# Reordering small work around one TensorE stream in a two-block transformer kernel: unit copies on ScalarE, sums on VectorE, four places for gates, and the order of fetches

## The chip, the cores and the metric

The kernel runs on one core of one Trainium2 chip. The metric is the device time of one execution in microseconds (us), as the median of several runs. TensorE is PE in the rows, its weight loads PEld, VectorE DVE, ScalarE ACT, GpSimd POOL, and SyncE, which only issues DMAs, SP.

## The reference

Two blocks work on one sequence of 256 tokens with 1024 features, everything in float32. Cut to what matters here, the first block is:

```python
u = modulate(rmsnorm(h, g_ff1), sh1, sc1)
h = h + 0.5 * gt1 * swiglu(u, w1_gate, w1_up, w1_down)          # 2816 wide
u = modulate(rmsnorm(h, g_mix), sh2, sc2)
q, k, va, xm, op, ga, gb = split(u @ w_in)                      # 7 x 1024 columns
ya = diff_attention(q, k, va)                                   # 8 heads
xc = silu(causal_conv(xm, conv_w, conv_b))                      # width 4
yb = mlstm_chunkwise(xc @ w_mq, xc @ w_mk, xm @ w_mv, gates)    # 4 heads
merged = sigmoid(ga) * (ya @ w_proj_a) + sigmoid(gb) * (yb @ w_proj_b)
h = h + gt2 * (merged @ w_out)
u = modulate(rmsnorm(h, g_ff2), sh3, sc3)
h = h + 0.5 * gt3 * swiglu(u, w2_gate, w2_up, w2_down)          # 2816 wide
```

The shifts, scales and gates (sh, sc, gt) are columns of `silu(c) @ w_ada`. The second block has a gated delta-rule layer and a sparse attention layer; of these only a table of biases, copied 128 times into DRAM, matters here.

## The kernel before

Every engine has its own program, a Python function (`tensor`, `vector`, `scalar`, `gpsimd`, `sync`) in which the order of the work is written out by hand. An engine works its list strictly in order. Waits are on semaphores; `pe.at("7", "p1", ...)` is the value that TensorE's semaphore has when that product is done.

Weights are fetched by SP into the ring `W`, four slots of 2 MB each: a fetch waits until the product that read the slot's last content has closed it, and everything behind it in SP's list waits too. Beside them SP fetches pieces of `w_ada` (`fetch_chunk`, 512 KB each) into the ring `AR` of four buffers; VectorE turns each piece into a column of `mods` (`v_ada_chunks`), which gives its buffer back.

The large products are done in a seven-product form (Strassen's, in Winograd's variant). For the units of the list `U7` (xm 1, va 0, va 1, then ga, gb, op, pa, pb in two halves each) one unit is this. TensorE makes products p1 and p2, then p6, p5 (`t_u7_first`), then p7, p3, p4 (`t_u7_second`), each of 16 instructions. Products accumulate in the same PSUM bank, and ScalarE must copy a bank out between them: `s1` after p1 and before p6, `u2` after p6 and before p7, `s5` after p5 and before p3, `u3` after p7 and before p4, and at last `c21`. VectorE makes the sums of weights: t1 and t2 (`v_t7_12`, needed by p6 and p5), t3 (needed by p7), t4 (needed by p4), and combines the copies (`v_u7_c1`, `v_u7_c22`).

A loop over steps j = 0 to 31 (37 on VectorE) interleaves the units with the rest of the layer. Unit 0 (xm 1) has p1 to p5 in step 2 and p7 to p4 in step 3; steps 4 to 7 have units 1 and 2 and the products `t_ml_qk`, whose weights `mqk` are fetched when the slot of xm 0 is closed; steps 8 to 15 have q and k; from step 16 on an even step has the first part of a unit and an odd step the second, so step 18 has the first part of unit 4 (ga 1) and step 19 its second. Beside them lie the heads of the differential attention: `s_da_exp` (exponentials, ScalarE), `v_da_scores` and `v_da_weights` (VectorE), and those of the mLSTM: `v_ml_scores` (VectorE), `s_ml_weights` (exponentials), `s_ml_mix`. `v_xc` makes two channels of the causal convolution: their sums on VectorE, the tanh on ScalarE (`s_conv`), and the silu on VectorE.

In `scalar`, the copy `s1` of a unit stands at the end of the step:

```python
                if 1 <= j < 3:
                    s_conv(e, "xc", 2 * j - 2)
                    s_conv(e, "xc", 2 * j - 1)
...
                if 12 <= j < 20:
                    s_da_exp(e, j - 12)
...
                        s_u7_s1(e, i, first7(e, i))
```

The second feed-forward (f2) begins with four half-sized gates (`t_gate`: columns 0 and 1, token halves 0 and 1). They take their PSUM banks in turn from the ring `L` of three banks, so that the fourth needs the bank that the first had; `v_gate` on VectorE gives it back, and `v_su` stands ahead of it there. Ten blocks in the seven-product form follow (`t_gu`, `s_gu`, `v_t`, `v_gu`), in pairs of banks from `Q`. `s_silu_c2` makes the second block's condition vector with two tanh on ScalarE, each with a partner on VectorE.

## Time and profile before

| | before |
|---|---|
| median of 3 runs | 1197.99 us (1197.72 to 1201.65) |
| time of the profiled execution | 1200.79 us |
| its span in the profile | 1199.0 us |
| TensorE busy | 1172.9 us, 98% |
| TensorE weight loads busy | 1082.5 us, 90% |
| VectorE busy | 735.8 us, 61% |
| ScalarE busy | 351.7 us, 29% |
| GpSimd busy | 82.9 us, 7% |
| data moved by DMA | 241.78 MB, mean 202 GB/s |

A row of the timeline is one run of like instructions: its start in us from the beginning of the span, its length in us, engine, line, operation, output and inputs, count, and in brackets the idle time of the engine ahead of it and what ended it. All instructions are recorded at the helper's line (L189 is every matmul, L195 every activation), so a row is told by its tiles and its time. Matmul rows overlap their successor by some 0.17 us. Times of the profile belong to one execution, 2.8 us slower than the median.

### The profile page before, as it was taken

To read this page: it belongs to the slowest core of one execution; us is meant where nothing else is said; L and a number is where in the kernel's file an instruction comes from. 1 tells how busy PE (TensorE), PEld (TensorE's weight loads), DVE (VectorE), ACT (ScalarE), POOL (GpSimd) and SP (SyncE) were. 2 spreads that over 40 slices of the span, in tenths; PEclk is the share of its full clock that TensorE was granted. 3 is DMA by queue.
4 is the path that set the end of the run, shared out by engine and by line. 5 is a ranking of instruction groups with operands and counts; after the bars stand their busy time and mean duration, and the time that the engine had idled before them with its cause. 6 is when DMAs were issued, how large, how long until landed. Compare 5 with 4: busy or idle time off the path is not lost.

```text
span 1199.0 us, 21314 instructions
## 1 busy us (share of the span) xinstructions
PE 1172.9 (98%) x8862; PEld 1082.5 (90%) x8862; DVE 735.8 (61%) x1658; ACT 351.7 (29%) x996; POOL 82.9 (7%) x104
## 2 busy tenths in 40 slices
PE   9999999979999899999899999999999999999997
PEld 7889999978878899999899999997888998887887
DVE  4458888575138667882798878657754331167642
ACT  2111210232124455311312120245224431046542
POOL 0000000100012000012100000220002110000111
PEclk9999999989999899999999999999999999999999
DMA  9969957952465534578499966756333543542311
GB/s 343 356 211 311 313 157 247 357 206 93 167 225 147 195 129 169 204 271 300 135 365 310 302 238 210 272 180 242 96 109 141 198 153 113 176 131 81 108 70 36
DMA packets 164272, 241.78 MB, mean 202 GB/s; under 512 B 14033, under 2 KB 112559, under 8 KB 164176
## 3 DMA queue, kind: packets, MB, share of 16 engines
q1 hardware_dynamic: 156256, 230.45, 57.0%
q10 hardware_dynamic: 6784, 5.74, 1.6%
q0 software_dynamic: 1136, 4.22, 1.1%
q8 instruction: 70, 1.15, 0.4%
q14 instruction: 26, 0.21, 0.1%
HBM read 236.82 MB, written 4.62 MB: 201 GB/s over the span
## 4 chain that ended last, share of the span: by engine, by line
PE 85%; DVE 8%; ACT 3%; DMA 2%; issue 1%; POOL 0%; DVEq 0%; ACTq 0%
PE ps L189 83%; DVE arena L198 2%; PE ps L192 2%; DVE tmps L204 1%; DMA slots<-in_w_down 1%; ACT U L195 1%; ACT arena L195 1%; DVE x L198 1%; ACT tmps L195 1%; DVE arena L207 1%; DMA bias_row<-rows 0%; DVE rstd L216 0%; DMA arena<-bias_row 0%; DVE slots L198 0%; DVE slots L207 0%
## 5 line engine op out<-in xcount | busy, mean ns | idle before, releaser
L189 PE MATMUL ps<-U,slots 128*128 128x128 f32 (+2 forms) x2800 | 479.2, 330 | 2.1 <-DVE arena L198 1.4
L189 PEld LDWEIGHTS ps<-U,slots 128*128 128x128 f32 (+1 forms) x2800 | 419.7, 190 | 43.3 <-issue 4.7
L189 PE MATMUL ps<-arena,slots 128*128 128x128 f32 (+1 forms) x1776 | 237.8, 294 | 0.6 <-DMA slots<-in_w_down 0.6
L189 PEld LDWEIGHTS ps<-arena,slots 128*128 128x128 f32 x1776 | 225.4, 192 | 9.5 <-DMA slots<-in_w_down 0.8
L195 ACT ACTIVATE tmps<-ps 128x256 f32<-128x256 f32 (+2 forms) x151 | 57.3, 382 | 349.6 <-PE ps L189 327.6
L207 DVE CUSTOM_DVE_ANT_0 arena<-arena,tmpA 128x1024 f32<-128x1024 f32 x96 | 116.5, 1254 | 21.5 <-DMA arena<-in_w_adaT 21.1
L195 ACT ACTIVATE arena<-ps 128x256 f32<-128x256 f32 (+3 forms) x150 | 59.5, 415 | 170.6 <-PE ps L189 166.5
L189 PE MATMUL ps<-arena 128*128 128x128 f32 (+7 forms) x940 | 101.9, 287 | 1.0 <-DVE arena L198 1.0
L189 PEld LDWEIGHTS ps<-arena 128*128 128x128 f32 (+2 forms) x940 | 92.5, 181 | 9.8 <-issue 4.2
L189 PE MATMUL ps<-ABT,arena 128*128 128x128 f32 (+5 forms) x752 | 81.9, 271 | 1.3 <-ACT tmps L195 1.3
L189 PEld LDWEIGHTS ps<-ABT,arena 128*128 128x128 f32 (+3 forms) x752 | 72.5, 174 | 2.3 <-DVE tmpA L204 1.5
L189 PE MATMUL ps<-x 128*128 128x128 f32 (+1 forms) x384 | 53.1, 301 | 10.1 <-ACT arena L195 10.1
L189 PEld LDWEIGHTS ps<-x 128*128 128x128 f32 x384 | 50.7, 208 | 11.5 <-DVE arena L204 6.7
L198 DVE TENSOR_TENSOR arena<-slots,arena 128x1024 f32<-128x1024 f32 (+1 forms) x44 | 58.6, 1331 | 0.6
L195 ACT ACTIVATE arena<-arena,st 128x128 f32<-128x128 f32 (+2 forms) x128 | 48.5, 405 | 35.2 <-DVE st L201 35.2
L189 PE MATMUL ps<-tmpA,slots 128*128 128x128 f32 x432 | 52.6, 275 | 0.0
L189 PEld LDWEIGHTS ps<-tmpA,slots 128*128 128x128 f32 x432 | 50.4, 192 | 0.0
L204 DVE SCALAR_TENSOR_TENSOR tmps<-arena,hw,tmps 128x256 f32<-128x256 f32 x96 | 46.5, 485 | 3.4
L189 PE MATMUL ps<-U,arena 128*128 128x128 f32 (+1 forms) x320 | 46.3, 296 | 0.0
L198 DVE TENSOR_TENSOR slots<-slots 128x1024 f32<-128x1024 f32 (+1 forms) x35 | 45.1, 1289 | 0.4
L195 ACT ACTIVATE U<-U,mods,sm 128x128 f32<-128x128 f32 (+1 forms) x72 | 30.3, 493 | 46.3 <-DVE sm L204 32.2
L189 PEld LDWEIGHTS ps<-U,arena 128*128 128x128 f32 x320 | 42.0, 192 | 1.7
(199 smaller groups left out, 1140.7 us busy)
## 6 DMA issues: line engine op xcount, KB each, us to landing
slots<-in_w_in SPq DMA_DIRECT2D x14, 2048.0 KB, 10.1
slots<-in_w_down SPq DMA_DIRECT2D x16, 1408.0 KB, 9.7
slots<-in_w_gate SPq DMA_DIRECT2D x18, 1024.0 KB, 8.3
slots<-in_w_up SPq DMA_DIRECT2D x18, 1024.0 KB, 11.1
arena<-in_w_adaT SPq DMA_DIRECT2D x36, 512.0 KB, 6.0
arena<-in_ada_w1T SPq DMA_DIRECT2D x24, 512.0 KB, 7.0
slots<-in_a_in_w SPq DMA_DIRECT2D x6, 2048.0 KB, 9.8
slots<-in_b_in_w SPq DMA_DIRECT2D x12, 1024.0 KB, 5.5
```

The lines of the kernel that those rows point to most:

```text
L189: return Nothing() if self.e is None else self.e.matmul(*a, **k)
L192: return Nothing() if self.e is None else self.e.transpose(*a, **k)
L195: return Nothing() if self.e is None else self.e.activation(*a, **k)
L198: return Nothing() if self.e is None else self.e.tensor_tensor(*a, **k)
L204: return Nothing() if self.e is None else self.e.scalar_tensor_tensor(out=o, in0=i0, scalar=s, in1=i1, op0=op0, op1=op1)
L207: return Nothing() if self.e is None else self.e.tensor_tensor_reduce(*a)
```

## The change

- `scalar`: in the steps of the loop, `s1` and `u3` now stand ahead of the tanh of the convolution, of `s_ml_weights` and of `s_da_exp`; `s1` of unit 0 stands in step 1, ahead of the first tanh; `s_ml_mix` stays ahead of `u3`. The tanh of the later channels come in steps 3, 4 and 5. Ahead of f2's blocks, `s_silu_c2` comes behind the first block's `s1`, which waits for less.
- `vector`: the sums of unit 1 (t1, t2) stand between the first and the second pair of channels, its t3 behind them; the last pair of channels comes behind the sums of unit 2. Of the 20 pieces of `w_ada` in the first feed-forward's last stage, the last group has 8 in place of 6 and the one ahead of it 4 in place of 6; three of the eight come behind a residual.
- `tensor`: f2's four gates take their banks from a ring of four (bank 3, 0, 1, 2).
- `sync`: f2's weights of block b+2 are asked for ahead of block b's pieces.
- `gpsimd`: the two DMAs that write the biases 128 times into DRAM (`p_bias_rows`, 1.5 MB each) are issued when unit 0's p1 is done, and not behind the sum of squares n3.

```diff
@@ -434,10 +434,10 @@
             fetch("f2 gu", 1)
             e.wait_ge(*pe.at("7", "p3", "pb", 1))
             for b in range(11):
+                if b < 9:
+                    fetch("f2 gu", b + 2)
                 for g, c in CHUNKS["f2"].get(b, ()):
                     fetch_chunk(g, c)
-                if b < 9:
-                    fetch("f2 gu", b + 2)
             for p in range(4):
                 fetch("f2 dn", 2 * p)
                 fetch("f2 dn", 2 * p + 1)
@@ -490,7 +490,7 @@
                 CHUNKS[f][b] = [(g0 + i // 4, i % 4) for i in range(n, n + m)]
                 n += m
 
-        DCHUNKS = [[(8 + n // 4, n % 4) for n in range(*r)] for r in ((0, 4), (4, 8), (8, 14), (14, 20))]
+        DCHUNKS = [[(8 + n // 4, n % 4) for n in range(*r)] for r in ((0, 4), (4, 8), (8, 12), (12, 20))]
 
         def v_ada_chunks(e, chunks):
 
@@ -943,9 +943,11 @@
 
         actT = arena[:, 0:22 * T].rearrange("p (c t) -> p c t", t=T)
 
+        G2 = ring(*[banks[i][:, :] for i in (3, 0, 1, 2)])
+
         def gu_ring(f, c):
 
-            return L if f == "f2" or c < 3 or c > 7 else S if c < 5 else X
+            return G2 if f == "f2" else L if c < 3 or c > 7 else S if c < 5 else X
 
         def gu_of(f, b):
 
@@ -956,7 +958,7 @@
         def t_gate(e, f, c, tag, half=None, side=False):
 
             (g_, u_), j = gu_of(f, c // 2), c % 2
-            ps, free = L.open(f, "gu", c, half)
+            ps, free = gu_ring(f, c).open(f, "gu", c, half)
             for w in free:
                 e.wait_ge(*w)
             e.wait_ge(*arrived(f + " gu", c // 2))
@@ -3259,15 +3261,18 @@
             t_linear(e, "wo", 2, GA, mg, half=1)
             t_sums_half(e, "n3", 0)
             t_linear(e, "wo", 3, GA, mg, half=1)
+            for x in free_of(S3, 0):
+                e.wait_ge(*x)
             t_gate(e, "f2", 0, "n3", 0, side=True)
             t_sums_half(e, "n3", 1)
-            t_gate(e, "f2", 1, "n3", 0)
-            t_gate(e, "f2", 0, "n3", 1, side=True)
-            t_gate(e, "f2", 1, "n3", 1)
+            for n, (c, half) in enumerate(((1, 0), (0, 1), (1, 1))):
+                for x in free_of(L, (0, 1, 2)[n]):
+                    e.wait_ge(*x)
+                t_gate(e, "f2", c, "n3", half, side=n == 1)
             for x in free_of(X):
                 e.wait_ge(*x)
             t_gu(e, "f2", 1)
-            for x in free_of(L):
+            for x in free_of(G2):
                 e.wait_ge(*x)
             for b in range(2, 11):
                 t_gu(e, "f2", b)
@@ -3495,8 +3500,9 @@
                 if p == 1:
                     v_scale(e, "n2", V("g_mix"), 32)
                 v_dn(e, "f1", p, sm[:, 96:104], "n1")
-            v_ada_chunks(e, DCHUNKS[3])
+            v_ada_chunks(e, DCHUNKS[3][:5])
             v_residual(e, "f1 dn", 3, sm[:, 96:104], "n1", 0)
+            v_ada_chunks(e, DCHUNKS[3][5:])
             v_root(e, "n2", 0)
             v_normed(e, "n2", 0)
             v_residual(e, "f1 dn", 3, sm[:, 96:104], "n1", 1)
@@ -3519,10 +3525,8 @@
                     if j == 36:
                         v_gated_b(e, 1, 0)
                     v_u7_c22(e, i)
-                if 1 <= j < 3:
-                    v_xc(e, j - 1)
-                if 4 <= j < 6:
-                    v_xc(e, j - 2)
+                if j in (1, 4):
+                    v_xc(e, j // 2)
                 if 5 <= j < 9:
                     v_ml_v(e, j - 5)
                 if j == 12:
@@ -3564,10 +3568,15 @@
                     i = (j - 2) // 2 if j < 8 else (j - 10) // 2
                     if j % 2 == 0:
                         v_t7_4(e, i)
-                    elif i < 12:
-                        if j != 7:
+                        if j == 2:
+                            v_t7_12(e, 1)
+                            v_xc(e, 1)
+                    elif i < 12 and j != 7:
+                        if j != 3:
                             v_t7_12(e, i + 1)
-                            v_t7_3(e, i + 1)
+                        v_t7_3(e, i + 1)
+                        if j == 5:
+                            v_xc(e, 3)
                 if j == 14:
                     v_t7_12(e, 3)
                     v_t7_3(e, 3)
@@ -3734,7 +3743,9 @@
         def s_gu_blocks(e, f, b0, first):
 
             for b in range(b0, 11):
-                s_gu(e, f, b, first if b == b0 else ())
+                s_gu(e, f, b, first[b - b0] if b < b0 + 2 else ())
+                if (f, b) == ("f2", 1):
+                    s_silu_c2(e)
                 if b > b0:
                     s_gu_tanh(e, f, b - 1)
                 s_gu_rest(e, f, b, free_of(TC) if b < b0 + 2 else ())
@@ -3758,7 +3769,7 @@
                     s_lambda(e)
                 if c == 9:
                     s_lambda_out(e)
-            s_gu_blocks(e, "f1", 5, [dve.at("lam"), s_rows.at("row")])
+            s_gu_blocks(e, "f1", 5, ([dve.at("lam"), s_rows.at("row")], []))
             s_squares_early(e, "n2")
             for half in range(2):
                 s_root(e, "n2", half)
@@ -3771,6 +3782,8 @@
             for j in range(32):
                 if 9 <= j < 17:
                     s_raw(e, ("q", "k")[(j - 9) % 2], (j - 9) // 2)
+                if j == 1:
+                    s_u7_s1(e, 0)
                 if 2 <= j < 10 and j % 2 == 0 or j >= 16 and j % 2 == 0:
                     i = (j - 2) // 2 if j < 10 else (j - 10) // 2
                     if j not in (2, 16):
@@ -3778,18 +3791,26 @@
                 elif 2 <= j < 8 or j >= 17:
                     i = (j - 2) // 2 if j < 8 else (j - 10) // 2
                     s_u7_mid(e, i)
-                if 1 <= j < 3:
-                    s_conv(e, "xc", 2 * j - 2)
-                    s_conv(e, "xc", 2 * j - 1)
-                if 4 <= j < 6:
-                    s_conv(e, "xc", 2 * j - 4)
-                    s_conv(e, "xc", 2 * j - 3)
                 if 15 <= j < 23:
                     s_da_mix(e, j - 15)
                 if 14 <= j < 22:
                     s_da_turn(e, j - 14)
                 if 4 <= j < 8:
                     s_ml_qk(e, j - 4)
+                if j >= 19 and j % 2 and j < 26:
+                    s_ml_mix(e, (j - 18) // 2)
+                if 2 <= j < 8 or j >= 16:
+                    i = (j - 2) // 2 if j < 8 else (j - 10) // 2
+                    if j % 2:
+                        s_u7_u3(e, i)
+                    elif j > 2:
+                        s_u7_s1(e, i, first7(e, i))
+                        if j >= 18 and U7[i - 1][0] in ("ga", "gb", "op"):
+                            s_u7_tanh(e, i - 1)
+                if j in (1, 3, 4, 5):
+                    c = (None, 0, None, 2, 4, 6)[j]
+                    s_conv(e, "xc", c)
+                    s_conv(e, "xc", c + 1)
                 if j in (9, 10):
                     e.wait_ge(*pe.at("mv", 3))
                     s_ml_turn(e, 2 * j - 18)
@@ -3803,7 +3824,8 @@
                 if 9 <= j < 17:
                     s_turned(e, ("q", "k")[(j - 9) % 2], (j - 9) // 2)
                 if 18 <= j < 26:
-                    (s_ml_mix if j % 2 else s_ml_weights)(e, (j - 18) // 2)
+                    if j % 2 == 0:
+                        s_ml_weights(e, (j - 18) // 2)
                     s_skip(e, j - 18)
                 if 12 <= j < 20:
                     s_da_exp(e, j - 12)
@@ -3814,14 +3836,6 @@
                 if 26 <= j < 28:
                     s_da_norm(e, 2 * j - 52)
                     s_da_norm(e, 2 * j - 51)
-                if 2 <= j < 8 or j >= 16:
-                    i = (j - 2) // 2 if j < 8 else (j - 10) // 2
-                    if j % 2:
-                        s_u7_u3(e, i)
-                    else:
-                        s_u7_s1(e, i, first7(e, i))
-                        if j >= 18 and U7[i - 1][0] in ("ga", "gb", "op"):
-                            s_u7_tanh(e, i - 1)
             for i in (11, 12):
                 s_u7_out(e, i - 1)
                 s_u7_s1(e, i)
@@ -3835,8 +3849,7 @@
             for half in range(2):
                 s_gate(e, "f2", 0, half)
                 s_gate(e, "f2", 1, half)
-            s_silu_c2(e)
-            s_gu_blocks(e, "f2", 1, [pool.at("mg", 1, 1), dve.at("cr", 1, 1)])
+            s_gu_blocks(e, "f2", 1, ([pool.at("mg", 1, 1)], [dve.at("cr", 1, 1)]))
             e.wait_ge(*pe.at("f2", "p4", 10))
             e.dma_start(ABT[:, :, :].rearrange("p i n -> p (i n)")[:, 0:64], a["lvls"]).then_inc(*s_in["lvl"].up("lvl"))
             s_squares_early(e, "n4")
@@ -3958,6 +3971,8 @@
         def gpsimd(e):
             p_bias(e)
             p_squares(e, "n2")
+            e.wait_ge(*pe.at("7", "p1", "xm", 1))
+            p_bias_rows(e)
             for pair in range(4):
                 p_rotate(e, "q", pair)
                 p_rotate(e, "k", pair)
@@ -3973,7 +3988,6 @@
             e.wait_ge(*dve.at("mod", 17))
             load_c(e, 1)
             p_squares(e, "n3")
-            p_bias_rows(e)
             p_squares(e, "n4")
             p_blocks(e)
             p_final(e)
```

## Rows read from the trace of the kernel before

**Rows 1.** The page, busy time of each engine:

```profile
PE 1172.9 (98%) x8862; PEld 1082.5 (90%) x8862; DVE 735.8 (61%) x1658; ACT 351.7 (29%) x996; POOL 82.9 (7%) x104
```

**Rows 2.** Timeline of TensorE, the rows with waits, and warm ones beside them:

```profile
219.85 12.55 PE L189 MATMUL ps<-arena,slots 128*128 128x128 f32 x110 [0.65 <-DMA slots<-in_w_down]
...
262.13 5.41 PE L189 MATMUL ps<-x 128*128 128x128 f32 x32 [6.51 <-ACT arena L195]
...
391.63 3.84 PE L189 MATMUL ps<-x 128*128 128x128 f32 x32 [0.64 <-ACT arena L195]
...
413.02 6.70 PE L189 MATMUL ps<-x 128*128 128x128 f32 x32 [2.99 <-ACT arena L195]
...
428.24 2.05 PE L189 MATMUL ps<-U,slots 128*128 128x128 f32 x16 [0.73 <-ACT rstd L195]
...
436.00 3.74 PE L189 MATMUL ps<-x 128*128 128x128 f32 x32
...
440.57 1.47 PE L189 MATMUL ps<-arena,ABT 128*128 128x257 f32 x6
...
585.60 7.41 PE L189 MATMUL ps<-U,slots 128*128 128x128 f32 x64 [1.38 <-DVE arena L198]
594.32 3.81 PE L189 MATMUL ps<-ABT,arena 128*128 128x128 f32 x32 [1.32 <-ACT tmps L195]
```

**Rows 3.** Windows: stretch, length, busy time by engine, granted clock, DMA share, GB/s:

```profile
259.00:265.00 6.00, 2.87 (x13) 2.90 (x14) 4.05 (x8) 1.11 (x3) 0.00 (x0) 0.50 0.14 44
413.00:419.00 6.00, 5.98 (x28) 6.00 (x29) 0.40 (x2) 1.35 (x2) 0.00 (x0) 0.50 0.86 308
253.00:260.00 7.00, 2.62 (x24) 2.43 (x22) 6.50 (x16) 2.02 (x4) 0.00 (x0) 0.90 0.95 300
578.00:584.00 6.00, 6.00 (x56) 6.00 (x54) 3.58 (x8) 4.91 (x11) 0.00 (x0) 1.00 0.83 262
```

**Rows 4.** Timeline of ScalarE, the copies that the waits ended on:

```profile
252.49 1.28 ACT L195 ACT_TABLE_LOAD   x1
...
261.62 0.37 ACT L195 ACTIVATE arena<-ps 128x256 f32<-128x256 f32 x1
...
409.66 0.80 ACT L195 ACTIVATE tmps<-tmps,gates 128x256 f32<-128x256 f32 x2 [4.59 <-DVE tmps L198]
...
412.52 0.36 ACT L195 ACTIVATE arena<-ps 128x256 f32<-128x256 f32 x1
...
593.79 0.38 ACT L195 ACTIVATE tmps<-ps 128x256 f32<-128x256 f32 x1 [0.76 <-DVE tmpA L204]
```

**Rows 5.** Timeline of VectorE, the sums and results that TensorE and ScalarE meet:

```profile
233.06 0.95 DVE L216 RECIPROCAL rstd<-rstd 128x128 f32<-128x128 f32 x1 [3.43 <-ACT rstd L195]
...
250.33 1.23 DVE L198 TENSOR_TENSOR x<-slots,x 128x1024 f32<-128x1024 f32 x1
...
256.50 0.99 DVE L204 SCALAR_TENSOR_TENSOR arena<-tmps 128x256 f32<-128x256 f32 x2
...
401.25 1.23 DVE L198 TENSOR_TENSOR x<-slots,x 128x1024 f32<-128x1024 f32 x1
...
421.60 0.29 DVE L207 CUSTOM_DVE_ANT_0 arena<-ps,cst 128x128 f32<-128x128 f32 x1 [8.20 <-PE ps L189]
...
434.01 0.56 DVE L204 SCALAR_TENSOR_TENSOR ABT<-ps,tmps 128x384 f32<-128x384 f32 x1 [0.93 <-ACT tmps L195]
...
587.23 1.23 DVE L198 TENSOR_TENSOR arena<-slots,arena 128x1024 f32<-128x1024 f32 x1
```

**Rows 6.** Timeline of the DMA issues on SP and on GpSimd:

```profile
206.38 1.62 SPq L225 DMA_DIRECT2D slots<-in_w_down  x2
...
576.47 0.95 POOL L225 DMA_DIRECT2D bias_rows<-bias_row  x1
584.75 0.90 POOL L225 DMA_DIRECT2D bias_rows<-bias_row  x1 [7.33 <-ACT tmps L195]
...
597.83 0.43 SPq L225 DMA_DIRECT2D slots<-in_w_gate  x1
```

## The prediction

> **What bounds the kernel now.** I read the page's busy times first: TensorE is busy 98% of the span, no other engine over 61% [rows 1]. So only what lets TensorE stand still, or run slowly, can move the end. Then I read TensorE's timeline for its waits. The change touches seven of them [rows 2]: 0.65 us for a down weight at 219.85, 6.51 us at 262.13, 0.64 at 391.63, 2.99 at 413.02, 0.73 at 428.24, 1.38 at 585.60 and 1.32 at 594.32. That is 14.22 us. Then I asked the windows for the granted clock. It is 0.50 (1.2 GHz in place of 2.4) from 259 to 265 and from 413 to 419 us [rows 3], right behind the two long waits. So 32 instructions take 5.41 and 6.70 us there, where the same form takes 3.74 warm [rows 2]: another 1.67 and 2.96 us, 4.63 together. All in all 18.85 us hang on these places. Last I read ScalarE's, VectorE's and SP's rows around each place, to see which of the things that TensorE needs came last, and which would come last then.
>
> **First unit (262.13).** TensorE ends p1 and p2 at 262.13 − 6.51 = 255.62. p6 needs t2 and the copy s1. t2 was there at 251.56 [rows 5]. s1 ran at 261.62 [rows 4], though p1 had ended a product earlier than p2: two warm products, 32 instructions, take 3.74 us, less the 0.17 by which a row overlaps the next one, so one takes 1.79 [rows 2], and p1 was done at 253.83. ScalarE had four convolution tanh ahead of s1 and waited for VectorE's sums in each. With s1 in step 1 the copy is over at 254.2 (0.37 long), 1.4 us before p6 wants it. The wait goes, and the cold clock with it: 6.51 + 1.67 = 8.18.
>
> What is late next? p7 needs t3 (VectorE made it right behind t2, so by 252.8) and u2, and nothing stands ahead of u2 now but the tanh of two channels, whose sums end at 256.5 [rows 5]; u2's product p6 ends at 257.4. p4 needs t4 and u3. VectorE makes t4 behind the first pair of channels, at 258.7, and p4 starts at 255.62 + 4 × 1.79 = 262.8. Then come t1 and t2 of unit 1, which wait for p6 and p5 of unit 0 (257.4, 259.2): done by 261.1. TensorE wants them only after p4, the first `t_ml_qk` and p1, p2, about 271. The second pair of channels moves from 262 to 266 and is wanted by the second `t_ml_qk` at 275; the others are shifted as TensorE is. I cost these moves at nothing; what hides them are margins of 4 us for t4 and of 9 and more for the others. Were VectorE's queue later than that, each us beyond would be paid.
>
> One cost moves with it: ScalarE loads the table for the tanh in 1.28 us, at 252.49 before [rows 4], when TensorE still had p1 to do. Now the load comes behind s1 and ends at 255.5. The first tanh is over at 255.9; VectorE meets it at 256.50, when its second sum is done [rows 5]. So this is hidden too, by 0.6 us.
>
> **The biases' DMAs.** They leave f2's start, where nothing waited for them, and come to 253.8 us on GpSimd, where nothing else is queued before 326. There they meet mqk. Times are now those of before less 0.65, as TensorE comes that much earlier (next part). mqk moved from 253 to 260 at a share of 0.95: 6.66 us of all DMA engines. One bias DMA moved between 578 and 584 at 0.83: 4.99 us [rows 3]. It was issued at 576.47 and the second at 584.75 [rows 6], so the first would be moving from about 254.9. If they share evenly, both are through at 252.7 + 6.66 + 4.99 = 264.4. TensorE now wants mqk when p4 ends, at 254.97 + 5 × 1.79 = 263.9. So I put 0.5 us on the path. Bounds: nothing, if mqk's packets go first (259.4); and, if both bias DMAs went ahead, another 5.0 us, plus up to 2.96 for a clock that falls again, 8.5 in all. I take the value near the lower end, as the second DMA is issued 8.28 us after the first, when mqk is all but there. The Trainium skill (DMA: Bandwidth & Descriptors, Queues, rings and completion order) says that a DMA engine takes turns between the queues that have work for it, packet by packet. That rule speaks against the change: it denies mqk the right of way. By it the sum is 18.35, by the lower bound 18.85, and the case with both bias DMAs ahead is all but ruled out. No row of before shows SP's queue and the biases' at work together.
>
> **Down weights (219.85).** SP asked for the last two down blocks at 206.38 [rows 6], behind the 13th and 14th piece, which waited for VectorE. With four pieces in that group they are asked for when the 12th is, some 9 us earlier, so the 0.65 goes. The eight pieces of the last group are eaten by VectorE at about 1.15 us each, five of them ahead of the residual (TensorE's product is done near 226), three behind, over by 231, while it waited for ScalarE's root until 233.06 anyway, 3.43 us long [rows 5]. Nothing to pay.
>
> **Step 16, 18 and 19.** At 391.63 and 413.02 s1 again came last. In step 18 ScalarE waited until 409.66 for VectorE to run the mLSTM's exponentials, then ran four exponentials of the attention, and s1 at 412.52 [rows 4]. p1 ended at 413.02 − 2.99 − 1.79 = 408.24; t2 was there at 402.5 [rows 5]. Ahead of them, s1 and the tanh of the unit before (1.06 us) are over by 409.7, when those exponentials begin as before: the move costs nothing. Gone are 2.99 + 2.96, and 0.64 in step 16. The 0.73 at 428.24 was u3 behind four exponentials; ahead of them it is copied before p3 ends. Next late: at step 19 TensorE waits 0.8 us for VectorE to empty a score bank, now as before; VectorE had stood idle for 8.20 us ahead of those scores [rows 5] and TensorE comes 5.95 earlier, so 2.2 us are left. In steps 20 to 24 `s_ml_weights` moves behind s1 and a tanh: in step 20 s1 ends at 434.8, the tanh at 435.9, the exponentials at 436.7, VectorE's product of them at 437.3 in place of 434.6 [rows 5]. TensorE reads it at 440.57 [rows 2]. The cover is 3.3 us, and 6 if the move had cost nothing.
> Sum: 0.64 + 5.95 + 0.73 = 7.32.
>
> **f2's start.** The fourth gate waited 1.38 us for the bank of the first, which VectorE gave back at 585.5. In a ring of four it has its own. Then p6 waited 1.32 us for s1 at 593.79 [rows 4], behind the two tanh of `s_silu_c2`. Now TensorE runs on from 584.22: gate to 587.8, p1 to 589.6, s1 by 590.0, p2 to 591.4, and t2 is there at 588.5 [rows 5]. `s_silu_c2`'s second tanh ends at 593.0, u2 is wanted at 594.9. Sum: 2.70.
>
> **Fetches of f2.** SP asked for f2's fourth weight block at 597.83 [rows 6], behind pieces that waited for VectorE; it will at 572.5, when its slot is free. TensorE never waited there, so no gain; it is cover for the 2.70, and the pieces themselves are asked for in the same rhythm.
>
> **Sum.** 0.65 + 8.18 + 7.32 + 2.70 = 18.85, less 0.5: 18.35. The profiled execution took 1200.79 (span 1199.0), and would take 1182.4 (span 1180.7). Its time is 2.80 over the median, so the median would be 1197.99 − 18.35 = 1179.6.
>
> **Rivals.**
> (a) The order moves the waits only in part: some 4 to 10 us come back, as VectorE or a DMA is late next: mqk late by its upper bound is 8.0 more, `s_ml_weights` 1 to 2 us beyond its cover in each of three steps 3 to 6. For it: TensorE's other needs were never tested this early. Against: the margins above. Time 1183 to 1190.
> (b) The clock falls all the same behind what small waits remain (0.8 us, and 0.5 for mqk): 2 to 3 us once or twice, 1182 to 1186. Against: before, waits of 1.38 and 1.32 us stood 7 us apart with full clock.
> (c) No change within 0.3%: the two long waits remain. That needs s1 not to be what TensorE waited for; but t2 was there 4 and 7 us before. 3 in 100.
> (d) Slower: f2's pieces come behind 2 MB weight blocks, where the DMA share is high, and VectorE waits for a piece with the block's combination queued behind it, so TensorE finds its banks closed. It decides when a piece is over 3 us late in each of the nine blocks; 3 us × 9 = 27, less 18.85: 1206. Against: only the first order changes, and from then on pieces and weights alternate as before. 3 in 100.
>
> **How the numbers follow.** Forecast 1179.6, chance 0.74 with its own range of 1177 to 1183; (b) 0.08; (a) 0.12; (c) 0.03; (d) 0.03. Low end: 1176.8, should the waits of 0.8, 0.5 and the like shrink too. High end: 1186, which takes in (b) and the nearer part of (a). A measurement of this kernel tells 0.3%, 3.6 us, from no change. Faster by more: 0.94, within: 0.03, slower: 0.03.
>
> **What would show it.** TensorE's timeline without waits over 1 us from 219 to 600; the clock at 1.00 throughout; s1 of unit 0 right behind the copies of xm; a short wait for mqk, or none, ahead of the first `t_ml_qk`; the fourth gate with no wait. Wrong would be: a wait on VectorE near 265, 275 or in steps 21, 23; a wait on a DMA of 2 us or more; a clock of 0.50 anywhere past 20 us.

## The result, and the profile after

The changed kernel takes 1185.67 us, median of four runs (1184.41 to 1185.74). The kernel before took 1197.86 beside it (four runs, 1197.33 to 1201.65). The ratio is 0.9889, with a 95% interval from 0.9868 to 0.991: about 1.1% faster, small but clear of the noise. The forecast was 1179.6 and its range 1176.8 to 1186.0: the time lies inside by 0.3 us, and 6.1 us above the forecast.

| | before | after |
|---|---|---|
| median, us | 1197.86 | 1185.67 |
| profiled execution, us | 1200.79 | 1185.74 |
| its span, us | 1199.0 | 1183.9 |
| mean granted clock | 0.994 | 0.998 |

The two profiled executions are 15.05 us apart where 18.35 were predicted. The other 3 us of the miss lie between the medians and the profiled executions; the last experiment takes that up.

The page of the changed kernel, busy time by engine. It answers to [rows 1]:

```profile
PE 1167.5 (99%) x8862; PEld 1078.0 (91%) x8862; DVE 737.2 (62%) x1658; ACT 351.4 (30%) x996; POOL 85.3 (7%) x104
```

TensorE has the same 8862 instructions as in [rows 1] and is busy 5.4 us less: most of that is the clock's part (1.67 + 2.96 from [rows 2]). The windows of the changed kernel, with the columns of [rows 3], over p6 and p5 of the first unit and of step 18:

```profile
254.00:260.00 6.00, 6.00 (x56) 6.00 (x55) 5.51 (x9) 2.17 (x5) 0.10 (x1) 1.00 1.08 378
400.00:406.00 6.00, 6.00 (x56) 5.62 (x55) 3.42 (x7) 5.15 (x20) 0.57 (x1) 1.00 1.05 391
```

The granted clock is 1.00 where it was 0.50. Now TensorE's timeline of the changed kernel, the rows that answer to [rows 2] and the new waits:

```profile
216.40 14.90 PE L189 MATMUL ps<-arena,slots 128*128 128x128 f32 x132
...
254.47 3.74 PE L189 MATMUL ps<-x 128*128 128x128 f32 x32
...
264.47 3.72 PE L189 MATMUL ps<-arena,slots 128*128 128x256 f32 x16 [0.90 <-DMA slots<-in_w_mk]
...
382.67 3.74 PE L189 MATMUL ps<-x 128*128 128x128 f32 x32
...
400.59 3.74 PE L189 MATMUL ps<-x 128*128 128x128 f32 x32
...
411.95 1.95 PE L189 MATMUL ps<-U,slots 128*128 128x128 f32 x16
...
480.31 3.84 PE L189 MATMUL ps<-x 128*128 128x128 f32 x32
...
507.32 3.84 PE L189 MATMUL ps<-x 128*128 128x128 f32 x32 [0.41 <-DVE x L198]
...
575.90 3.74 PE L189 MATMUL ps<-ABT,arena 128*128 128x128 f32 x32
...
593.59 2.02 PE L189 MATMUL ps<-ABT,slots 128*128 128x128 f32 x16 [1.45 <-ACT tmps L195]
...
1034.28 1.71 PE L189 MATMUL ps<-arena 64*128 64x256 f32 x16 [1.47 <-DVE arena L222]
```

All seven waits of [rows 2] are gone. There are new ones: 0.90 for mqk, some small ones near 480 and 507, 1.45 at 593.59, and 1.47 at 1034.28, a place that the change does not touch. To see what each is worth I took the start of the same instruction in both traces and followed how far the changed kernel is ahead:

| stretch | ahead at its end, us | gained | predicted |
|---|---|---|---|
| up to 169 us | 0.19 | 0.19 | 0 |
| down weights, to 231 | 1.09 | 0.90 | 0.65 |
| first unit (267.38 against 258.04) | 9.34 | 8.25 | 8.18 |
| mqk, to 308 | 8.17 | -1.17 | -0.5 |
| steps 16 to 20, to 451 | 16.38 | 8.21 | 7.32 |
| steps 22 on and the blocks behind, to 561 | 15.30 | -1.08 | 0 |
| f2's start, to 704 | 16.81 | 1.51 | 2.70 |
| a wait of 1.24 at 816 (1.05 before) | 16.61 | -0.20 | 0 |
| the attention's scores, 1034, to the end | 15.06 | -1.55 | 0 |

The stretches that the change aimed at gave what was predicted or more, except f2's start. What is missing was given back at four places: 1.17, 1.08, 1.55, and 1.2 of f2's start. (At f2's start both waits of before were gone: the lead grew by 3.20 us until 590, and 1.69 of that was lost again at 593.59.)

### The profile page after: what moved, and what is told of

Same layout as the page of the kernel before. It is cut to its first block, busy times and chain, and to the rows that moved or that the text cites. A ratio compares the mean times of both kernels' runs of the same rounds, so it can differ in the third digit from the quotient of the medians.

```text
span 1183.9 us, 21320 instructions
## 1 busy us (share of the span) xinstructions
PE 1167.5 (99%) x8862; PEld 1078.0 (91%) x8862; DVE 737.2 (62%) x1658; ACT 351.4 (30%) x996; POOL 85.3 (7%) x104
## 3 DMA queue, kind: packets, MB, share of 16 engines
q8 instruction: 70, 1.15, 0.4%
## 4 chain that ended last, share of the span: by engine, by line
PE 85%; DVE 8%; DMA 3%; ACT 2%; issue 1%; POOL 0%; DVEq 0%; SPq 0%; ACTq 0%
PE ps L189 83%; DVE arena L198 3%; PE ps L192 2%; DMA slots<-in_w_mk 1%; DVE x L198 1%; DVE tmps L204 1%; ACT U L195 1%; DVE arena L207 1%; DMA slots<-in_w_proj_b 1%; ACT tmps L195 1%; DVE slots L198 0%; DMA bias_row<-rows 0%; DVE arena L204 0%; DVE slots L207 0%; ACT arena L195 0%
## 5 line engine op out<-in xcount | busy, mean ns | idle before, releaser
L189 PE MATMUL ps<-x 128*128 128x128 f32 (+1 forms) x384 | 48.5, 284 | 0.6 <-DVE x L198 0.4
L189 PEld LDWEIGHTS ps<-x 128*128 128x128 f32 x384 | 46.3, 192 | 1.8 <-DVE x L198 0.9
```

What stands on the lines that cost most here:

```text
L189: return Nothing() if self.e is None else self.e.matmul(*a, **k)
```

## Experiments: the four places where time was given back

Each of the first four kernels is the changed kernel with one thing mended. They ran on one chip, where the kernel before took 1200.59 (seven runs, 1197.01 to 1202.33). A single mend is about 0.1%, less than these intervals can tell from one another, so their verdicts come from TensorE's timeline. "Ahead" below is always measured against the changed kernel's own profiled execution, from a shared instruction ahead of the place to one behind it. The changed kernel was timed only in the first group, and the kernel before had medians of 1197.86 there and of 1199.85 to 1200.59 in the three groups behind it. So where a median is set against 1185.67 below, up to 2.7 us of it can be the group, and the trace decides.

**A ring's phase.** TensorE's banks are handed out in turn, and f2's gates opened four banks of the ring of three before the change. In a ring of their own they no longer do, so every later tile that comes from the ring of three sits one bank further.

```
             for b in range(2, 11):
                 t_gu(e, "f2", b)
+            _, free = L.open("skipped")
+            L.close(free, "skipped")
             t_downs(e, "f2", "n4")
```

> The changed kernel, with one more open and close of the ring of three banks behind f2's blocks, so that the down projection starts one bank further on. The trace of the changed kernel shows a new wait of 1.47 us of TensorE for a bank late in the program (at 1034.28 us), where the trace of before shows none. Theory: the ring of four took four opens out of the ring of three, and 4 is 1 more than 3, so from f2 on every later tile sits in another bank; at the gate ahead of the attention's scores the bank asked for was last used by z 1 and not z 0, whose VectorE result comes later. Then the extra open puts every tile back where it was before: the wait of 1.47 goes, nothing is added elsewhere, and the time is 1.5 us below the changed kernel's (about 1184.2). Rival: the wait is VectorE's lateness itself (its queue stands later relative to TensorE since f2), the bank is chance; then a wait of 1 to 1.5 us stays within 20 us of the place and the time stays at 1185.7.

It took 1183.94 us (four runs, 1182.3 to 1185.04), ratio 0.9867 with an interval of 0.9844 to 0.9889. TensorE's timeline of this kernel, at the attention's scores:

```profile
1033.58 1.71 PE L189 MATMUL ps<-arena 64*128 64x256 f32 x16
```

The wait of 1.47 is gone, and nothing like it stands elsewhere: between 965 and 1034 us 1.55 us are gained (0.85 behind, then 0.70 ahead). VectorE's timeline at the place, first of the changed kernel, then of this one:

```profile
1033.53 0.69 DVE L204 SCALAR_TENSOR_TENSOR arena<-tmps,ps 128x512 f32<-128x512 f32 x1 [6.22 <-ACT tmps L195]
1034.17 0.18 DVE L222 MEMSET arena<- 128x25 f32 x4
```
```profile
1034.38 0.69 DVE L204 SCALAR_TENSOR_TENSOR arena<-tmps,ps 128x512 f32<-128x512 f32 x1 [6.22 <-ACT tmps L195]
```

In the changed kernel TensorE starts the scores at 1034.28, behind z 1's result, which VectorE makes from 1033.53 to 1034.22. In this one it starts at 1033.58, 0.8 us before VectorE even begins that same result (1034.38): its bank is that of z 0, emptied 6.9 us earlier. VectorE was no earlier relative to TensorE's products; the bank was another. The theory holds, the rival (VectorE late in itself) does not. The other traces agree: every kernel with the ring of four and no extra open waits 1.47 us here, and every kernel with the old phase (the kernel before twice, this one, the gates on the ring of three, all four mends) has no wait and gains 1.54. The wait at 817 went from 1.24 to 1.55 here. It lies between 0.99 and 1.67 in the profiles of this study, those of the kernel before among them (1.05, 1.14). VectorE waits there for a small row to come back by DMA (2.29 us in the changed kernel's timeline). So I take the -0.20 of the table for scatter.

**One piece too many ahead of c22.**

```
-  ("f2", 18, {0: 3, 1: 4, 2: 3, 3: 3, ...
+  ("f2", 18, {0: 3, 1: 3, 2: 4, 3: 3, ...
```

> The changed kernel, with three weight pieces of the modulation in f2's block 1 and four in block 2, in place of four and three. The changed kernel's trace shows 1.45 us of wait of TensorE at 593.59 us for ScalarE. Theory: in block 2 ScalarE copies s1, then the tanh of block 1, then u2, and that tanh waits for VectorE's c22 of block 1, which stands behind four pieces at about 1.15 us each; with one piece fewer c22 comes 1.15 us earlier and the wait falls to about 0.3, 1.1 us off the time (1184.6). A part may come back one block later, behind the fourth piece of block 2. Rival: VectorE's c22 waits for something else (a piece's DMA, TensorE's product), and the wait keeps over 1.2 us.

It took 1184.6 us (1184.38 to 1184.94), ratio 0.9873 (0.9853 to 0.9894). TensorE at the place and ScalarE's tanh of block 1:

```profile
592.82 2.02 PE L189 MATMUL ps<-ABT,slots 128*128 128x128 f32 x16 [0.30 <-ACT tmps L195]
```
```profile
591.78 0.63 ACT L195 ACTIVATE tmps<-tmps 128x512 f32<-128x512 f32 x1 [4.13 <-DVE tmps L198]
```

In the changed kernel, that tanh and the copy u2 behind it on ScalarE, and VectorE's last piece and c22 ahead of them:

```profile
592.55 0.63 ACT L195 ACTIVATE tmps<-tmps 128x512 f32<-128x512 f32 x1 [5.29 <-DVE tmps L198]
593.08 0.64 ACT L195 ACTIVATE tmps<-ps 128x256 f32<-128x256 f32 x2
```
```profile
590.35 1.22 DVE L207 CUSTOM_DVE_ANT_0 arena<-arena,tmpA 128x1024 f32<-128x1024 f32 x1
...
591.49 0.69 DVE L198 TENSOR_TENSOR tmps<-ps,tmps 128x512 f32<-128x512 f32 x1
592.09 0.42 DVE L198 TENSOR_TENSOR tmps<-tmps,rstd 128x256 f32<-128x256 f32 x1
```

Read backwards: the product p7 of block 2 wants the copy u2 (593.08). u2 stands behind the tanh of block 1 on ScalarE, and that waited 5.29 us for VectorE's c22, which stands behind four pieces of 1.15 us each. With three, the wait is 0.30, and 1.15 us stay gained to 704 (0.38 behind, then 0.77 ahead). So the fourth piece of block 2 cost nothing.

**ScalarE's even steps from 20 on.** Here s1 and the tanh of the unit before go behind the weights, the exponentials and the roots again, in the even steps from 20 on only. The lines taken out and put back:

```
-                    elif j > 2:
+                    elif 2 < j < 20:
                         s_u7_s1(e, i, first7(e, i))
...
                     s_da_norm(e, 2 * j - 51)
+                if j >= 20 and j % 2 == 0:
+                    i = (j - 10) // 2
+                    s_u7_s1(e, i, first7(e, i))
+                    if U7[i - 1][0] in ("ga", "gb", "op"):
+                        s_u7_tanh(e, i - 1)
```

> The changed kernel, but in the even steps from 20 on ScalarE takes its old order: the mLSTM weights, the skip, the exponentials and roots first, then the copy s1 and the unit before's tanh. Steps 16 and 18 and the odd steps keep the new order. Theory: the new order in these steps bought nothing, since TensorE waited for no s1 there, and it makes VectorE's products of the scores 4.0 us late and puts table loads ahead of the roots, which makes the block's end late: 0.39 us of waits near 480 and 0.41 with part of the lead at 507, about 1.0 us together. Then TensorE's lead over the kernel before grows from 16.4 us at 467 and keeps to 523 (now 15.4 there), and the time falls by 1.0 us (1184.7). Rival: in the old order s1 comes last again now that TensorE is 16 us ahead of its old time, and waits of 0.5 us or more show up in steps 20 to 30; then the time is the same or higher.

It took 1184.71 us (1183.25 to 1185.32), ratio 0.9872 (0.9851 to 0.9894). From 451 to 561 us it gains 1.08 us on the changed kernel, all that the table shows lost, and no wait for s1 comes back. The five profiles with the old order in these steps (both of the kernel before among them) gain 1.08 or 1.09 here; the others that keep the new order differ from the changed kernel's by -0.13 to +0.37. Two places in the timelines show why. VectorE's product of the last score weights, then its root's reciprocal, in the changed kernel:

```profile
452.19 0.56 DVE L204 SCALAR_TENSOR_TENSOR ABT<-ps,tmps 128x384 f32<-128x384 f32 x1 [5.38 <-ACT tmps L195]
...
468.97 0.20 DVE L216 RECIPROCAL gates<-gates 128x8 f32<-128x8 f32 x1 [3.43 <-ACT gates L195]
```

and with the old even steps:

```profile
448.82 0.56 DVE L204 SCALAR_TENSOR_TENSOR ABT<-ps,tmps 128x384 f32<-128x384 f32 x1 [1.41 <-PE ps L189]
...
464.49 0.20 DVE L216 RECIPROCAL gates<-gates 128x8 f32<-128x8 f32 x1 [2.08 <-ACT gates L195]
```

VectorE is 3.4 us earlier at the first and 4.5 at the second, in a run that was 0.6 us behind at 451: 4.0 and 5.1. ScalarE's rows ahead of the second, in the changed kernel:

```profile
465.07 1.28 ACT L195 ACT_TABLE_LOAD   x1
466.36 1.06 ACT L195 ACTIVATE arena<-arena 128x1024 f32<-128x1024 f32 x1
467.44 1.28 ACT L195 ACT_TABLE_LOAD   x1
468.73 0.21 ACT L195 ACTIVATE gates<-gates 128x8 f32<-128x8 f32 x1
```

and with the old order:

```profile
462.96 1.28 ACT L195 ACT_TABLE_LOAD   x1
464.25 0.21 ACT L195 ACTIVATE gates<-gates 128x8 f32<-128x8 f32 x1
```

The tanh ahead of the root costs its own 1.06 us and a table load of 1.28, and the copy s1 ahead of both waits for its product. (Both kernels load tables 24 times; this load stood behind the root and now stands ahead of it.) TensorE hardly noticed at 440 us; it noticed 40 us later, when VectorE made the sums for its products late (480.31 and 507.32). Behind the reciprocal at 468.97 and up to 507 VectorE has one idle time over 0.2 us in the changed kernel, 0.32 at 501.05, where it waits for a weight of pb; with the old even steps it stands idle for 0.97 us at 467.00, 1.64 at 484.83 and 0.66 at 498.21.

**The biases' DMAs.**

```
             p_squares(e, "n2")
-            e.wait_ge(*pe.at("7", "p1", "xm", 1))
+            e.wait_ge(*pe.at("7", "p1", "va", 0))
             p_bias_rows(e)
```

> The changed kernel, but the biases' two DMAs on GpSimd wait for the product p1 of va's first block (behind the first unit) and not for p1 of the first unit. Theory: mqk, the 2 MB weights that TensorE waits for by 0.90 us at 264.47, comes late because the first bias DMA shares the DMA engines with it; with the biases some 9 us later that wait goes, and the time falls by 0.9 us (1184.8), unless the biases then meet the next weights, whose slots have more lead. Rival: mqk is late by itself, as it is asked for when a slot comes free and TensorE now comes 8 us earlier; then a wait of 0.7 us or more stays.

It took 1184.86 us (1182.42 to 1185.2), ratio 0.987 (0.9843 to 0.9897). The wait for mqk is gone, and 1.27 us are gained from 231 to 308 (0.84 behind, then 0.43 ahead). The DMA view from 250 to 268 us, the request with its median time to landing: in the changed kernel

```profile
bias_rows<-bias_row POOLq DMA_DIRECT2D x2, 1536.0 KB, 10.0
...
slots<-in_w_mk SPq DMA_DIRECT2D x1, 1024.0 KB, 12.9
```

and with the biases later

```profile
slots<-in_w_mk SPq DMA_DIRECT2D x1, 1024.0 KB, 9.5
```

It lands 12.9 us after its request beside the bias DMA and 9.5 without: 3.4 us for 1.5 MB on another queue. (mqk is 2 MB, w_mq and w_mk; this is the second half. In the kernel before it landed after 7.9 us; why it takes 9.5 here and not 7.9 stays open.) The DMA view of the changed kernel from 258 to 262 us, when both queues had work (GpSimd's is q0, SP's q1; packets, MB, share of the 16 engines):

```profile
q0 software_dynamic: 288, 1.33, 82.0%
q1 hardware_dynamic: 281, 0.28, 20.2%
```

Neither queue had the right of way: they moved 288 and 281 packets. But a packet of the biases carries 4.6 KB and one of mqk 1.0, so the biases had four fifths of the engines' time. The Trainium skill (DMA: Bandwidth & Descriptors, Queues, rings and completion order) says that an engine takes turns between queues packet by packet; these two rows agree. The prediction let them share evenly and put mqk at 264.4, and 251.50, where SP asks for it, plus 12.9 is 264.4. That agreement is in part luck, since neither the even share nor the free run of before (7.9) was there. What was off is the other side: TensorE wanted mqk at 264.47 - 0.90 = 263.57 and not 263.9, and another 0.27 went at instructions around it. In the nine profiles that keep the biases' place and the new first unit the wait for mqk is 0.66 to 1.13 us, so this is no single case. In this run the wait at 507 is absent too (another 0.37 gained from 308 to 561). The wait at 507 differs by itself: it was 0.26 to 0.53 us in seven profiles that kept the new order, and absent in this one and in one other (the silu put back). It follows VectorE's own wait for the weight of pb some 6 us earlier, 0.16 to 0.45 us in the seven and none in the two.

**All four together.**

> The four mends together: the extra open of the ring of three, three pieces in f2's block 1 and four in block 2, the old order of ScalarE in the even steps from 20, the biases behind p1 of va's first block. Theory: the four waits are apart, so that their gains add up: 1.47 + 1.15 + 1.3 + 0.9 = 4.8 us less than the changed kernel, 1180.9, at a clock of 1.00 throughout. Rival: with TensorE another 2.2 us ahead at 560, VectorE's pieces in f2's first blocks, which have no gap, are late by as much, and 2 us of wait come back near 592; then the time is 1182 to 1183.

It took 1180.79 us (five runs, 1179.16 to 1181.58), ratio 0.9838 with an interval of 0.9824 to 0.9851, beside 1199.85 for the kernel before (nine runs). That interval ends below the changed kernel's (0.9868 to 0.991): this version is faster than both kernels, 4.9 us faster than the changed one by the medians. Its trace is 5.04 us ahead of the changed kernel's from 169 us to the end (1172.65 against 1177.68 at the last wait, the start 0.01 behind). TensorE's rows at two of the four places:

```profile
590.09 2.02 PE L189 MATMUL ps<-ABT,slots 128*128 128x128 f32 x16 [0.29 <-ACT tmps L195]
...
1029.25 1.71 PE L189 MATMUL ps<-arena 64*128 64x256 f32 x16
```

The gains add up, and the rival's 2 us near 592 did not come.

## Experiments: each part of the change undone

These are the changed kernel with one part put back. The first three ran beside 1199.85 (nine runs), the others beside 1200.43 (17 runs) for the kernel before.

**The first unit.** ScalarE's `s_u7_s1(e, 0)` moves from step 1 back to step 2, behind the convolutions of channels 0 to 3, and VectorE's `v_xc` and `v_t7_12` go back to their steps.

```
-                if j == 1:
-                    s_u7_s1(e, 0)
...
-                if j in (1, 3, 4, 5):
-                    c = (None, 0, None, 2, 4, 6)[j]
+                if j in (1, 2, 4, 5):
+                    c = (None, 0, 2, None, 4, 6)[j]
                     s_conv(e, "xc", c)
                     s_conv(e, "xc", c + 1)
+                if j == 2:
+                    s_u7_s1(e, 0)
```

> The changed kernel with the first unit's part undone: ScalarE copies s1 behind four convolution tanh again, and VectorE's channels and sums stand as before; all the rest of the change stays, the biases' place too. Theory: 6.5 us of wait come back at the second product pair of the first unit, the clock falls to 0.50 behind it for 1.7 us more, and the 0.90 us for mqk goes, as TensorE wants it 8 us later: 1185.7 + 8.2 - 0.9 = 1193.0. Rival: the cold clock of before was not due to this wait alone; then the clock stays at 1.00 and the time is 1191.3. Second rival: part of the gain at steps 16 and 18 hung on this one, and the time is above 1194.

It took 1194.05 us (1193.03 to 1194.25), 8.4 more than the changed kernel; the ratio is 0.995 (0.9938 to 0.9963). Its trace falls 7.80 us behind the changed kernel's from 231 to 308 us. TensorE's row:

```profile
261.82 5.98 PE L189 MATMUL ps<-x 128*128 128x128 f32 x32 [6.66 <-ACT arena L195]
```

6.66 of wait, and 5.98 for the 32 instructions in place of 3.74 [rows 2], so the clock falls with the wait: 6.66 + 2.24 - 1.17 (mqk's part, gone again) = 7.73. (Another 0.63 of the 8.4 lies at the start, ahead of 169 us.) The part is worth what was predicted. The first rival (a clock that stays at 1.00) is out. The second expected over 1194, and the median is 1194.05; but between 308 and 451 us this trace keeps its distance to the changed kernel's within 0.01 us, so nothing of steps 16 and 18 hung on the first unit.

**Steps 16 on.** ScalarE's order from step 16 is put back (s1 with the tanh, u3 and the mix at their old places).

```
-                if 2 <= j < 8 or j >= 16:
+                if 2 <= j < 8:
...
+                if j >= 16:
+                    i = (j - 10) // 2
+                    if j % 2:
+                        s_u7_u3(e, i)
+                    else:
+                        s_u7_s1(e, i, first7(e, i))
+                        if j >= 18 and U7[i - 1][0] in ("ga", "gb", "op"):
+                            s_u7_tanh(e, i - 1)
```

> The changed kernel with ScalarE's order from step 16 on undone (s1, the tanh and u3 last in their steps again), all else of the change kept. Theory: 0.64 + 2.99 + 0.73 us of waits come back, and 2.96 of cold clock, and the 1.3 us go that the run with the old even steps from 20 on has shown the new order to cost: 1185.7 + 7.3 - 1.3 = 1191.7. Rival: ScalarE's wait ahead of s1 in step 18 is for VectorE's exponentials, which do not come earlier when TensorE does; TensorE is now 9 us ahead of before at this point, so the wait there would be 2.99 + up to 9, and the time up to 1200. Second rival: the clock stays at 1.00 and the time is 1188.7.

It took 1191.47 us (1190.02 to 1192.08), 5.8 more than the changed kernel; the ratio is 0.9929 (0.9917 to 0.9942). TensorE's row at step 18:

```profile
402.96 5.44 PE L189 MATMUL ps<-x 128*128 128x128 f32 x32 [2.98 <-ACT arena L195]
```

The waits of before are back within a hundredth (0.63, 2.98, 0.73), though TensorE comes here 10 us earlier: VectorE's exponentials come earlier with it, and the rival is out. From 308 to 451 us 6.96 are lost and from 451 to 561 1.08 regained, 5.87 in all. The clock fell for 5.44 - 3.74 = 1.70 us, where it cost 2.96 in the profile of before.

**f2's gates on the ring of three again.**

```
-            return G2 if f == "f2" else L if c < 3 or c > 7 else S if c < 5 else X
+            return L if f == "f2" else L if c < 3 or c > 7 else S if c < 5 else X
```

(and the waits for free banks around them as before the change)

> The changed kernel with f2's gates back on the ring of three banks. Theory: the fourth gate waits 1.38 us for its bank again, but the 1.45 us of wait for ScalarE ten us later falls to 0.1, since that ends with VectorE's c22 of block 1, whose time is set by a queue of pieces without a gap from 578 to 592 us and not by TensorE; and the ring's phase is that of before, so the 1.47 us at the attention's scores go. Time 1185.7 - 0.1 - 1.5 = 1184.2: the ring of four bought nothing. Rival: c22 moves with TensorE; then the wait of 1.38 is added to the 1.45, and the time is 1185.7 + 1.4 - 1.5 = 1185.6.

It took 1184.69 us (1183.98 to 1185.28), ratio 0.9874 (0.9861 to 0.9888): 1.0 less than with the ring of four. TensorE's rows:

```profile
570.26 7.41 PE L189 MATMUL ps<-U,slots 128*128 128x128 f32 x64 [1.38 <-DVE arena L198]
...
594.07 2.02 PE L189 MATMUL ps<-ABT,slots 128*128 128x128 f32 x16 [0.31 <-ACT tmps L195]
...
1033.26 1.71 PE L189 MATMUL ps<-arena 64*128 64x256 f32 x16
```

The 1.38 us are back at the gates, and the wait ten products later falls from 1.45 to 0.31. On balance 0.50 us are lost from 561 to 704, where the theory had next to nothing, and 1.55 gained at the scores. c22 came 0.5 later in this run. The timelines show why: the wait of 1.38 also makes p1 late, ScalarE's copy of it stands ahead of the first tanh of the silu (576.21, 574.59 in the changed kernel), and VectorE waits 0.43 us for that tanh at 576.86, ahead of the pieces. c22 moved with TensorE for a third of the way. So, as the pieces stood, the ring of four was worth 0.5 us where it was put in and cost 1.55 elsewhere.

**The silu's tanh ahead of f2's blocks again.**

```
                 s_gu(e, f, b, first[b - b0] if b < b0 + 2 else ())
-                if (f, b) == ("f2", 1):
-                    s_silu_c2(e)
...
+            s_silu_c2(e)
             s_gu_blocks(e, "f2", 1, ([pool.at("mg", 1, 1)], [dve.at("cr", 1, 1)]))
```

> The changed kernel with the two tanh of the mixer's silu ahead of f2's blocks again, as before the change. Theory: ScalarE copies s1 4.2 us later (578.5 us in the changed kernel's time), TensorE waits 2.6 us for it at 575.9, and of the 1.45 us of wait at u2 nothing is left, as that ends with VectorE's c22 at a time of its own: 1.2 us on balance, 1186.9; 1186.2 if c22 comes 0.7 earlier, as VectorE no longer waits for ScalarE's tanh at 577.8. Rival: c22 moves with TensorE, both waits are paid, and the time is 1188.3.

It took 1187.38 us (1187.22 to 1188.67), 1.7 more than the changed kernel; the ratio is 0.9898 (0.9881 to 0.9914). TensorE's row at the place, and the product that wants u2:

```profile
578.64 3.81 PE L189 MATMUL ps<-ABT,arena 128*128 128x128 f32 x32 [2.09 <-ACT tmps L195]
...
594.79 1.95 PE L189 MATMUL ps<-ABT,slots 128*128 128x128 f32 x16
```

2.09 us of wait for s1, and none at u2. From 561 to 704 this kernel falls back 0.65 us (0.49, then 1.14 behind), near the lower of the two figures that theory gave, but not for its reason: c22 came no earlier (VectorE still waits 0.70 us for ScalarE's second tanh); the wait for s1 was 2.09 in place of 2.6. The rest of the 1.7 is 0.73 us at the start, ahead of 169 us, and 0.34 at the wait of 817; neither belongs to the edit. So the two waits at f2's start were not 1.38 + 1.32 for the taking: behind both stood VectorE's c22 of block 1.

**f2's weight blocks behind the pieces again.**

```
             for b in range(11):
-                if b < 9:
-                    fetch("f2 gu", b + 2)
                 for g, c in CHUNKS["f2"].get(b, ()):
                     fetch_chunk(g, c)
+                if b < 9:
+                    fetch("f2 gu", b + 2)
```

> The changed kernel with f2's weight blocks asked for behind the block's pieces again. Theory: TensorE waits for no weight block of f2 either way, so the time is that of the changed kernel, 1185.7 within 0.5, with the fourth block asked for some 20 us later in the trace. Rival: with TensorE 15 us ahead of before, a weight block asked for behind the pieces comes late, and TensorE waits for a DMA by 0.5 us or more between 590 and 680. Second rival: the pieces come earlier, VectorE's c22 of block 1 with them, and the wait of 1.45 falls below 1.

It took 1184.9 us (1184.08 to 1186.57), ratio 0.9876 (0.9859 to 0.9893). From 561 to 704 us the distance to the changed kernel keeps at 0.91, and the wait at 594.50 is 1.45 as before. SP's timeline, first of the changed kernel:

```profile
557.38 0.38 SPq L225 DMA_DIRECT2D slots<-in_w_gate  x1
...
558.73 23.76 SPq L225 DMA_DIRECT2D arena<-in_ada_w1T  x4
582.53 0.43 SPq L225 DMA_DIRECT2D slots<-in_w_gate  x1
```

then of this one:

```profile
544.82 38.58 SPq L225 DMA_DIRECT2D arena<-in_ada_w1T  x4
583.44 0.43 SPq L225 DMA_DIRECT2D slots<-in_w_gate  x1
```

A whole weight block is asked for 26 us later and no instruction of TensorE waits for it. This part of the change is worth nothing in time, as predicted.

**f1's last pieces.** `DCHUNKS` is put back to groups of 4, 4, 6 and 6, all ahead of the residual.

```
-   ... in ((0, 4), (4, 8), (8, 12), (12, 20))]
+   ... in ((0, 4), (4, 8), (8, 14), (14, 20))]
...
-            v_ada_chunks(e, DCHUNKS[3][:5])
+            v_ada_chunks(e, DCHUNKS[3])
             v_residual(e, "f1 dn", 3, sm[:, 96:104], "n1", 0)
-            v_ada_chunks(e, DCHUNKS[3][5:])
```

> The changed kernel with six pieces in each of the last two groups of f1's down projection again, all ahead of the residual. Theory: TensorE waits 0.65 us for a down block near 219.6, and 0.9 us come back between 169 and 231 us, as the two traces show them; mqk's wait stays, since its request follows TensorE: 1186.6. Rival: mqk comes at a time of its own, and 0.9 us more on TensorE's side take its wait away: 1185.7.

It took 1188.25 us (five runs, 1187.07 to 1188.7), 2.6 more than the changed kernel; the ratio is 0.99 (0.9884 to 0.9917). TensorE's rows:

```profile
220.56 12.55 PE L189 MATMUL ps<-arena,slots 128*128 128x128 f32 x110 [1.34 <-DMA slots<-in_w_down]
...
233.51 0.46 PE L189 MATMUL ps<-ABT,cst 128*128 128x128 f32 x2 [0.41 <-POOL ABT L198]
...
266.81 3.50 PE L189 MATMUL ps<-arena,slots 128*128 128x256 f32 x15 [0.90 <-DMA slots<-in_w_mk]
```

From 169 to 231 us this execution loses 2.17, where the profile of before lost 0.90 and a second profile of before 0.59. The down block was 1.34 late and not 0.65, and the residual, behind VectorE's waits for pieces, was late too. Up to here this program is that of before. VectorE's row shows such a wait:

```profile
221.82 1.23 DVE L207 CUSTOM_DVE_ANT_0 arena<-arena,tmpA 128x1024 f32<-128x1024 f32 x1 [4.67 <-DMA arena<-in_w_adaT]
```

In all the runs that keep the new groups the distance between 169 and 231 us is the same within 0.01 us. So the edit took away a cost that differed between the three profiles that have the old groups (0.59, 0.90 and 2.17 us), and I had priced it from one of them. mqk's wait stays at 0.90, so the rival is out.

**The kernel before once more.** Nothing is edited.

> The kernel before once more, for its clock and its scatter. Theory: the clock falls to 0.50 behind both long waits in every execution, but the stretch at 0.50 begins at another distance behind the wait each time, so that the 32 instructions behind them take between 5.4 and 6.7 us where 3.74 is the warm figure; with the start (the first 170 us) 2 us apart between runs, that gives the scatter of 1197 to 1202. Rival: in some executions one of the two stretches stays at 1.00 (3.74 us), and those are the runs near 1197.

It took 1200.56 us (twelve runs, 1197.45 to 1202.44), ratio 1.0005 (0.9995 to 1.0016). TensorE's rows behind the two long waits, which answer to two of [rows 2]:

```profile
262.01 5.59 PE L189 MATMUL ps<-x 128*128 128x128 f32 x32 [6.51 <-ACT arena L195]
...
413.09 5.17 PE L189 MATMUL ps<-x 128*128 128x128 f32 x32 [2.99 <-ACT arena L195]
```

The waits are the same. The cold instructions take 5.59 and 5.17 in place of 5.41 and 6.70 [rows 2], 1.35 us less together, which is the difference of the spans (1199.0 and 1197.6) within 0.1. In no profile of this study did the clock stay at 1.00 behind one of the long waits: what they cost was 1.67, 1.85 and 2.24 us behind the first, and 2.96, 1.43 and 1.70 behind the second. The expectation laid the difference to where the stretch at 0.50 begins; at the second place it is its end: the granted clock from 413 to 416 us is 0.50 and 0.51 in the two profiles, from 416 to 419 it is 0.50 and 1.00.

That is the gap between these two executions. It is not what spreads the kernel over 1197 to 1202: the mean clock is on record for the 45 executions timed beside the experiments, and it does not go with the time (correlation -0.09). The two stretches at 0.50 together are worth 0.004 of it (0.994 before, 0.998 after the change). The five under 1198 us have 0.993 to 0.995, the five over 1202 have 0.993 or 0.994. This speaks against the rival too, by which the runs near 1197 would have the higher clock. The start may be a larger part: the same instruction near 169 us stands up to 2.4 us apart between the profiles. What gives the rest stays open, since only one execution of each kernel is profiled.

## Why the prediction was right, and where it was not

The time lies in the stated range, and the main parts did what the prediction said: the two long waits went, and the clock's fall with them. But the forecast had a range of its own, 1177 to 1183, with a chance of 0.74, and the time is 2.7 us above that. It is inside the stated range only because the high end of 1186 took in rival (b), which did not happen, and the nearer part of (a), which did. That it held by 0.3 us is luck. Two things were off: about 3.3 us of the change was given back, and the base was 2.8 us too low. Of the signs that the prediction named, the clock is at 1.00 behind every place (only the last 4 us of the program, behind TensorE's last rows, are at 0.50, as the last 2 were before the change), and no wait for a DMA reaches 2 us; "without waits over 1 us from 219 to 600" fails by the 1.45 at 593.59.

- **The first unit (8.18):** right. 8.25 in the trace, and 7.80 when undone, with mqk's 1.17 in it. The clock fell with the wait when the part was put back, so the wait was its condition here.
- **mqk (-0.5):** the mechanism was right, two queues that share the engines, and the landing right to 0.1 us, though the share was by packets and not even. The term was 0.67 too small, because TensorE wanted it 0.3 earlier and lost another 0.27 around it. The two DMAs were not both through before mqk, as the upper bound had it.
- **Down weights (0.65):** right in kind, 0.90 in the trace, and between 0.6 and 2.2 in the profiles that have the old groups.
- **Steps 16, 18, 19 (7.32):** right, 8.21 in the trace; the waits that were moved behind came with no new one until 451 us. The waits for a score bank that were left (0.81) stayed at 0.81: they moved with TensorE.
- **Steps 20 to 24:** here the prediction named the thinnest cover, 3.3 us for `s_ml_weights`, and costed the move at nothing. At the place itself that was right. The step that failed is where it stopped: it looked for the reader at 440.57 and not for what VectorE's lead would be worth 40 us on, and it did not price the table load ahead of the root. 1.08 us, and all of it came back with the old order there.
- **f2's start (2.70):** the step that failed most. It counted two waits as gone, and checked s1, t2 and the u2 of the next product. It did not check the u2 of block 2, which ScalarE does behind a tanh that waits for VectorE. From 578.6 to 592.5 us VectorE's queue has no gap, so TensorE's earlier arrival only lengthened the wait there: 1.51 us in place of 2.70. One piece moved to the next block gave 1.15 back.
- **The ring's phase:** not in the prediction at all. It costed the ring of four as local. Four opens taken from a ring of three shift every later tile by one bank, and 460 us later one of them met a bank that was still in use: 1.55 us. None of the rivals had it.
- **The base:** I took 2.80 us off, the distance of the profiled execution to the median of three runs. Over 17 runs the median of before is 1200.43, so the profiled 1200.79 was a usual time and the three runs were low (two of the three near 1198). Without that step the forecast is 1182.4. The four corrections (0.67 + 1.08 + 1.19 + 1.55) and the 0.20 at 816 make it 1187.1, and what came out larger than priced (0.19 + 0.25 + 0.07 + 0.89) takes 1.4 off again: 1185.7, against 1185.74 in the profiled execution.
- **The rivals:** (a), a part given back by what is late next, is what happened, at its near end: 5.0 us were given back where the prediction had 0.5, by VectorE, ScalarE, a DMA and a bank, and 1185.67 lies in its 1183 to 1190. It had a chance of 0.12. The two costs that it named by size (mqk at its upper bound, `s_ml_weights` past its cover at the place) were not the ones. (b) did not happen: behind 0.90, 1.45 and 1.47 us of wait the clock stayed at 1.00, and behind 2.09 too when the silu was put back. (d) did not happen: no weight or piece of f2 was late.

## What to carry to other kernels

When a wait is removed, follow the next needs of the engine for as long as the others' queues have no gap, and not only to the next reader: two waits can cover a third need that is late in its own time, and then their full price is not there to be had. When a buffer is taken out of a ring, or put in, count the opens modulo its length, since the phase of every later use moves with it; one skipped open puts it back. And price an edit against several executions where a DMA or a clock is in the sum: here the same wait cost 0.6 to 2.2 us, and the same cold stretch 1.4 to 3.0.
